# Norms of keys and queries per token in a gated delta-rule mixer, and the last weight slots in halves

**Profile.** How to read it: one execution, slowest core, us unless ns; L and a number is a source line. 1 busy time by engine, 2 the same in 40 slices (tenths; PEclk the granted TensorE clock), 3 DMA queues, 4 the chain that set the end, 5 groups by cost and what they waited for, 6 DMA issues and landing times.

```text
span 2501.7 us, 39527 instructions
## 1 busy us (share of the span) xinstructions
PE 2408.7 (96%) x16102; PEld 2122.2 (85%) x16102; DVE 1860.3 (74%) x2179; ACT 1416.6 (57%) x1578; POOL 0.2 (0%) x4
## 2 busy tenths in 40 slices
PE   7999999999999999999999998999999999999997
PEld 7999989889998898876998875788888888888786
DVE  7665755577657554785555785889999999989888
ACT  4555543445545433433343432678888888777665
POOL 0000000000000000000000000000000000000000
PEclk9999999999999999999999998999999999999999
DMA  6333465343344553413443412899999999999897
GB/s 250 135 119 137 148 236 200 145 165 124 121 148 168 220 199 141 168 69 135 186 191 120 165 35 102 319 367 396 420 420 419 421 420 416 386 350 363 334 351 285
DMA packets 105300, 593.40 MB, mean 237 GB/s; under 512 B 17440, under 2 KB 17824, under 8 KB 48800
## 3 DMA queue, kind: packets, MB, share of 16 engines
q1 hardware_dynamic: 95888, 585.40, 60.8%
q10 hardware_dynamic: 9232, 5.47, 0.8%
HBM read 589.79 MB, written 1.05 MB: 236 GB/s over the span
## 4 chain that ended last, share of the span: by engine, by line
PE 76%; DVE 16%; issue 4%; ACT 3%; DMA 1%; DVEq 0%; ACTq 0%; POOLq 0%; PEldq 0%; SPq 0%
PE bank L2593 22%; PE bank L628 21%; PE bank L913 13%; DVE wlo L718 6%; PE bank L1779 5%; PE bank L1181 2%; DVE ring_lo L887 2%; PE bank L1196 1%; ACT whi L712 1%; DVE big L3071 1%; PE bank L1986 1%; PE bank L2534 1%; PE bank L2624 1%; DMA ring<-in_stream 1%; PE bank L2030 1%
## 5 line engine op out<-in xcount | busy, mean ns | idle before, releaser
L718 DVE TENSOR_TENSOR wlo<-ring,whi 128x2048 fp32r<-128x2048 f32 x428 | 972.1, 2286 | 102.2 <-ACT whi L712 100.0
L712 ACT ACTIVATE whi<-ring 128x2048 fp32r<-128x2048 f32 x431 | 818.8, 1910 | 84.9 <-PE bank L2593 53.9
L2593 PE MATMUL bank<-whi,xhi 128*128 128x256 f32 (+1 forms) x1344 | 407.9, 329 | 5.1 <-POOLq L3083 2.0
L2593 PE MATMUL bank<-wlo,xhi 128*128 128x256 f32 (+1 forms) x1344 | 394.1, 318 | 0.0
L887 DVE TENSOR_TENSOR ring_lo<-ring,slot_hi 128x1024 fp32r<-128x1024 f32 x160 | 192.4, 1222 | 136.8 <-ACT slot_hi L864 125.6
L2593 PEld LDWEIGHTS bank<-whi,xhi 128*128 128x128 f32 x1344 | 255.2, 190 | 37.0 <-DVE wlo L718 17.5
L2593 PEld LDWEIGHTS bank<-wlo,xhi 128*128 128x128 f32 x1344 | 256.0, 190 | 17.0
L628 PE MATMUL bank<-xhi,whi 128*128 128x256 f32 x864 | 245.9, 285 | 2.5 <-DVE xlo L590 1.3
L628 PE MATMUL bank<-xlo,whi 128*128 128x256 f32 x864 | 245.7, 284 | 0.0
L628 PE MATMUL bank<-xhi,wlo 128*128 128x256 f32 x864 | 245.7, 284 | 0.0
L864 ACT ACTIVATE slot_hi<-ring 128x1024 fp32r<-128x1024 f32 x160 | 166.5, 1052 | 110.0 <-PE bank L913 79.7
(11 more groups left out here) (532 smaller groups left out, 4435.1 us busy)
## 6 DMA issues: line engine op xcount, KB each, us to landing
ring<-in_stream SPq DMA_DIRECT2D x555, 1024.0 KB, 7.4
par<-in_par ACTq DMA_DIRECT2D x2, 2048.0 KB, 10.0
con<-in_con SPq DMA_DIRECT2D x1, 1216.0 KB, 11.4
X<-in_x SPq DMA_DIRECT2D x2, 512.0 KB, 4.0
out_y<-X SPq DMA_DIRECT2D x2, 512.0 KB, 2.6
par<-in_par ACTq DMA_DIRECT2D x2, 448.0 KB, 6.2
par<-in_par ACTq DMA_DIRECT2D x2, 157.5 KB, 4.3
con<-in_con SPq DMA_DIRECT2D x1, 64.0 KB, 5.0
```

Of the source, the lines that this page charges most:

```text
L712: act.activation(whi[:, place_of(tag, k), :], src, ACT.Copy).then_inc(act_done, AC.step(tag + f".w{k}"))
L718: v.tensor_tensor(wlo[:, at, :], src, whi[:, at, :].bitcast(F32), ALU.subtract).then_inc(slots_split, 1)
L2593: mm = pe.matmul(out, left, right, start=start and i == 0, stop=stop and i == len(pairs) - 1)
```

**Old kernel.**

- time before, median of 3 runs: 2504.18 us (2502.64 to 2508.89)
- the profiled execution's own time: 2503.51 us
- span of its trace: 2501.7 us
- granted TensorE clock, mean: 0.986
- busy: TensorE / VectorE / ScalarE: 96% / 74% / 57%
- projections of both mixers (first and last start): 995.8 to 1474.5 us

**Reference program.**

```python
def l2norm(t):
    return t * lax.rsqrt(jnp.sum(t * t, -1, keepdims=True) + L2_EPS)

# in gated_deltanet
    qkv = jax.nn.silu(causal_depthwise_conv(jnp.concatenate([q, k, v], -1), sc_w))
    q, k, v = l2norm(heads(q)), l2norm(heads(k)), heads(v)
    beta = jax.nn.sigmoid(b_logit)
    g = -jnp.exp(a_log) * jax.nn.softplus(a_logit + dt_bias)
    o = chunk_gated_delta_rule(q, k, v, g, beta)
    o = o * lax.rsqrt(jnp.mean(o * o, -1, keepdims=True) + RMS_EPS) * on_g
    o = o * jax.nn.silu(heads(z))

# in chunk_gated_delta_rule: chunks of 64 tokens, 4 heads of 128
    q = q * (Dk ** -0.5)
    kb = k * beta[..., None]
    vb = v * beta[..., None]
    decay = jnp.exp(jnp.where(causal, g[..., :, None] - g[..., None, :], -jnp.inf))
    lower = jnp.where(strict, jnp.einsum('bhncd,bhnjd->bhncj', kb, k) * decay, 0.0)
    rhs = jnp.concatenate([vb, kb * jnp.exp(g)[..., None]], axis=-1)
    sol = lax.linalg.triangular_solve(eye + lower, rhs, left_side=True, lower=True, unit_diagonal=True)
    attn = jnp.einsum('bhncd,bhnjd->bhncj', q, k) * decay
    # then four steps of the state: q * exp(g), k * exp(g_last - g), u, w, attn
```

**Modification.** The keys' squares and the queries' squares are now summed into columns, with tokens on partitions. The keys' inverse norms go into the decay factors, into the factors of the two token-major key tiles, and, by one broadcast of beta over the norm, into the other operand of the key products. The queries stay unnormalised until the output: there their inverse norms, with the factor 1/sqrt(128), are taken into the mean square and into the scale of the output norm. Slots 10 and 11 are projected in halves at other places, and the last 16 long taps have moved. The core of the diff:

```diff
 mix_tensor
             spread(2, 0, "bcg")
+            for n in range(5, 8):
+                project(n)
+            def token_sums(name, at):
...
+                        mm = pe.matmul(PS[5][:, col:col + 1], y[:, h, t * P:(t + 1) * P], c("ones")[:, 0:1], start=True,
+                                       stop=True)
...
+            token_sums("k", 0)
+            pe.wait_ge(vec_done, VE.at(tag + "e.lo"))
+            broadcast((2, 3), 0, "bce")
+            project(8)
+            pe.wait_ge(vec_done, VE.at(tag + "kcol"))
...
+            mm.then_inc(pe_done, PE.step(tag + "kr"))
+            project(9)
+            pe.wait_ge(vec_done, VE.at(tag + "kr.lo"))
             broadcast((0, 1), 1, "bcb")
-            for n in range(5, 9):
-                project(n)
...
-                    mm = pe.matmul(PS[5][0:4, n * T:(n + 1) * T], hot[:, 3 - h:7 - h], y[:, h, :],
-                                   start=(h == 0), stop=(h == 3))
-            project(9)
-            pe.wait_ge(vec_done, VE.at(tag + "kq.lo"))
-            broadcast((4, 5), 0, "bck")
-            broadcast((2, 3), 1, "bcq")
-            project(10)
-            pe.wait_ge(vec_done, VE.at(tag + "kq"))
+            token_sums("q", 8)
+            project_half(10, w10, 0)
+            pe.wait_ge(vec_done, VE.at(tag + "kb"))
             for i, src in enumerate((kbT, dq)):
...
-            broadcast((4, 5), 0, "bce")
-            project_half(11, w11, 0)
-            pe.wait_ge(vec_done, VE.at(tag + "qg"))
+            pe.wait_ge(act_done, AC.at(tag + "l2q"))
             turn_tokens((4, 5), dk, "trk")
-            project_half(11, w11, 1).then_inc(slots_used, 1)
+            project_half(10, w10, 1).then_inc(slots_used, 1)
...
             turn(1, 4, mNT[:, 1, :], "N")
+            project_half(11, w11, 0)
             for t in range(NT):
...
                 per_head(t, 3 * t, mN[:, t, :], mNT[:, t, :], "N2T")
+            project_half(11, w11, 1).then_inc(slots_used, 1)
 mix_scalar
+                if n == 7:
+                    act.activation(knorm, PS[5][:, 0:8], ACT.Sqrt, bias=eps_rms[:, 0:1])
...
-            act.activation(norms, PS[5][0:4, :], ACT.Sqrt, bias=eps_rms[0:4, 0:1])
...
+            act.activation(qnorm, PS[5][:, 8:16], ACT.Sqrt, bias=eps_rms[:, 0:1])
 mix_vector
             short_conv(6)
+            taps(5)
+            v.reciprocal(knorm, knorm)
+            v.tensor_tensor(kcol..., small[:, 88:112]..., knorm..., ALU.mult)
+            short_conv(7)
+            v.tensor_tensor(flat(ET), flat(ET), knorm.unsqueeze(2).to_broadcast([P, NT * 4, CHUNK]), ALU.mult)
             taps(3)
-            taps(2)
-            short_conv(7)
-            taps(3)
-            taps(8)
-            v.reciprocal(norms, norms)
-            v.tensor_tensor(row_both[32:36, :, :], norms..., row_both[0:4, :, :]..., ALU.subtract)
+            v.tensor_tensor(row_both[32:36, 1, :], PS[5][0:4, P:P + T], row_both[0:4, 1, :]..., ALU.subtract)
             short_conv(8)
-                v.tensor_tensor(dkf[:, half], dkf[:, half], PS[4 + i][:, :], ALU.mult)
+            taps(4)
...
-                v.scalar_tensor_tensor(out=dqf[:, half], in0=dqf[:, half], scalar=float(P) ** -0.5, in1=PS[2 + i][:, :],
-                                       op0=ALU.mult, op1=ALU.mult)
-            short_conv(9)
-            taps(6)
+            taps(4)
...
             VE.mark(tag + "kdec")
-            taps(3)
+            short_conv(9)
+            v.reciprocal(qscale[:, 0:8], qnorm)
...
+            taps(2)
...
                  .then_inc(vec_done, VE.step(tag + f"IN2{t}"))
-            taps(3)
+            taps(4)
...
             masked(0)
+            taps(3)
...
+                if lev == 0:
+                    taps(62 - 46 - 2 - 4 - 3)
...
+                v.tensor_tensor(ss, ss, qscale[:, 8 + 4 * t:12 + 4 * t], ALU.mult)
...
+                v.tensor_tensor(rn, rn, qscale[:, 4 * t:4 * t + 4], ALU.mult)
```

More of the change, by code:

```diff
@@ L1730, in build @@
         both = attn[:, 0, 0:KD * 36].rearrange("p (k n) -> p k n", n=36)
-        hot = sb("hot", [P, 7])
+        lazy = small[:, 144:200]
+        knorm, qnorm, kcol, qscale = lazy[:, 0:8], lazy[:, 8:16], lazy[:, 16:40], lazy[:, 40:56]
         nw = fm(10396, 4)
@@ L1852, in mix_tensor @@
             spread(2, 0, "bcg")
+            for n in range(5, 8):
+                project(n)
+            def token_sums(name, at):
+                y = sq[name][:, :, :].rearrange("p t n -> p (t n)").rearrange("p (b t) -> p b t", t=T)
+                for t in range(NT):
+                    for h in range(4):
+                        col = at + t * 4 + h
+                        mm = pe.matmul(PS[5][:, col:col + 1], y[:, h, t * P:(t + 1) * P], c("ones")[:, 0:1], start=True,
+                                       stop=True)
+                mm.then_inc(pe_done, PE.step(tag + "ss" + name))
+            pe.wait_ge(act_done, AC.at(tag + "sq5"))
+            token_sums("k", 0)
[3 more added lines that the diff above has]
+            pe.wait_ge(vec_done, VE.at(tag + "kcol"))
+            for t in range(NT):
+                mm = pe.transpose(PS[5][0:4, (t + 1) * P:(t + 2) * P], kcol[:, t * 4:t * 4 + 4], ident)
+            mm.then_inc(pe_done, PE.step(tag + "kr"))
+            project(9)
+            pe.wait_ge(vec_done, VE.at(tag + "kr.lo"))
             broadcast((0, 1), 1, "bcb")
-            for n in range(5, 9):
-                project(n)
             pe.wait_ge(act_done, AC.at(tag + "sq7"))
-            for n, name in enumerate("kq"):
-                y = sq[name][:, :, :].rearrange("p t n -> p (t n)").rearrange("p (b t) -> p b t", t=T)
-                for h in range(4):
-                    mm = pe.matmul(PS[5][0:4, n * T:(n + 1) * T], hot[:, 3 - h:7 - h], y[:, h, :],
-                                   start=(h == 0), stop=(h == 3))
-            mm.then_inc(pe_done, PE.step(tag + "ssq"))
-            project(9)
-            pe.wait_ge(vec_done, VE.at(tag + "kq.lo"))
-            broadcast((4, 5), 0, "bck")
-            broadcast((2, 3), 1, "bcq")
-            project(10)
-            pe.wait_ge(vec_done, VE.at(tag + "kq"))
+            token_sums("q", 8)
+            w10 = rg.take(pe).rearrange("p (k n) -> p k n", n=UNIT)
+            pe.wait_ge(act_done, AC.at(tag + "ev8"))
+            project_half(10, w10, 0)
+            pe.wait_ge(vec_done, VE.at(tag + "kb"))
             for i, src in enumerate((kbT, dq)):
@@ L1878, in mix_tensor @@
                 mm.then_inc(pe_done, PE.step(tag + f"kk{i}"))
-            pe.wait_ge(vec_done, VE.at(tag + "e.lo"))
-            broadcast((4, 5), 0, "bce")
-            w11 = rg.take(pe).rearrange("p (k n) -> p k n", n=UNIT)
-            pe.wait_ge(act_done, AC.at(tag + "ev9"))
-            project_half(11, w11, 0)
-            pe.wait_ge(vec_done, VE.at(tag + "qg"))
+            pe.wait_ge(act_done, AC.at(tag + "l2q"))
             turn_tokens((4, 5), dk, "trk")
-            project_half(11, w11, 1).then_inc(slots_used, 1)
+            project_half(10, w10, 1).then_inc(slots_used, 1)
             pe.wait_ge(vec_done, VE.at(tag + "attn"))
@@ L1893, in mix_tensor @@
             turn(1, 4, mNT[:, 1, :], "N")
+            w11 = rg.take(pe).rearrange("p (k n) -> p k n", n=UNIT)
+            pe.wait_ge(act_done, AC.at(tag + "ev9"))
+            project_half(11, w11, 0)
             for t in range(NT):
@@ L2112, in mix_scalar @@
             act.activation(rows[5][:, 0:4], rows[5][:, 0:4], ACT.Exp).then_inc(act_done, AC.step(tag + "rows"))
-            act.activation(row_both[0:4, :, :], smb[0:4, 0:2 * T].rearrange("p (j t) -> p j t", j=2), ACT.Copy)\
-               .then_inc(act_done, AC.step(tag + "gb.hi"))
+            act.activation(row_both[0:4, 0, :], rows[0], ACT.Copy).then_inc(act_done, AC.step(tag + "gb.hi"))
             evac(3)
@@ L2118, in mix_scalar @@
                 first_tap(n)
+                if n == 7:
+                    act.wait_ge(pe_done, PE.at(tag + "ssk"))
+                    act.activation(knorm, PS[5][:, 0:8], ACT.Sqrt, bias=eps_rms[:, 0:1])\
+                       .then_inc(act_done, AC.step(tag + "l2k"))
                 silu(n)
+                if n == 4:
+                    act.wait_ge(pe_done, PE.at(tag + "bcg"))
+                    act.activation(row_both[0:4, 0, :], rows[4], ACT.Copy).then_inc(act_done, AC.step(tag + "e.hi"))
                 if n == 5:
@@ L2124, in mix_scalar @@
             first_tap(8)
[L2125 to L2130, removed]
+            act.wait_ge(pe_done, PE.at(tag + "kr"))
+            act.activation(row_both[0:4, 1, :], PS[5][0:4, P:P + T], ACT.Copy).then_inc(act_done, AC.step(tag + "kr.hi"))
             silu(8)
@@ L2133, in mix_scalar @@
             first_tap(9)
-            act.wait_ge(pe_done, PE.at(tag + "bcq"))
-            act.activation(row_both[0:4, 0, :], rows[4], ACT.Copy).then_inc(act_done, AC.step(tag + "e.hi"))
+            act.wait_ge(pe_done, PE.at(tag + "ssq"))
```

(89 more changed lines are left out.)

**After the run.**

| | before | after |
|---|---|---|
| median of 5 runs | 2503.76 us | 2518.26 us |
| all runs | 2502.64 to 2508.89 | 2515.65 to 2521.39 |
| the profiled execution's own time | 2503.51 us | 2515.65 us |
| span of its trace | 2501.7 us | 2513.6 us |
| granted TensorE clock, mean | 0.986 | 0.983 |

The account below looks back on a forecast made before the run. TensorE and VectorE were taken as both nearly full in the second block's mixers. A subtraction 1 to 2 us earlier and 0.4 us more tail left 1.3 us per mixer, 2.6 in two: 2501.5 us, between 2491 and 2511.

Parts of the forecast that it names:

- TensorE reaches the chain 8 to 10 us sooner, with half of slot 11 then inside the chain: Ahead of the chain's first step: TensorE should arrive 8 to 10 us sooner, with half of slot 11 moved inside.
- The wait ahead of the key transposes and the slow half slot behind it go: On TensorE: the 2.47 us wait and the 5.00 us half slot should go, key products no longer awaiting query norms.
- The lead is waited off: In the chain: TensorE, arriving 8 to 10 us sooner, has nothing left to do ahead of the second level and waits.
- The seven taps take 5.7 us ahead of the subtraction: On VectorE, right ahead of the subtraction opening the chain's second level: seven taps at 0.82 us each, 5.7 us.
- Following VectorE step by step, the subtraction comes 1 to 2 us earlier: VectorE's instructions up to the subtraction opening the chain's second level: followed in order, it was to come 1 to 2 us earlier.
- 5 per mixer: VectorE's work in each mixer: estimated 5 us less, from reciprocal, products and norm rows lost against smaller work gained.
- The new sums cost half: On TensorE: two sums of 1.89 us become sixteen one-column products, estimated at 1 us each half.
- The square roots on ScalarE hold the keys' norms back: At the keys' norms: ScalarE's extra square roots delay them, part of the slower case near 2508 us.
- the rival: Strongest way to slower: TensorE's wait lowers its clock, square roots delay norms; 2 us per mixer lost, near 2508; chance 0.16.
- The lower clock: On TensorE in the chain: a new wait of over 5 us lowers its clock, within the case near 2508 us.
- Scaling by query norms adds 0.4 us to each tail: At the tail of each mixer: scaling by query norms was to add about 0.4 us.

**Why the prediction was wrong.**

The forecast was 2501.5 us, no change to speak of; measured were 2518.26 us. The main cause is the place of seven taps of the long convolution: 5.6 us of VectorE's work right ahead of the subtraction that opens the second level of the triangular inverse. They kept TensorE waiting for 5.79 us in each mixer, where it had waited 0.25, and the level behind ran at a lower clock, in 8.6 us instead of 5.8 in the second mixer and 8.3 in the first. With the seven taps moved ahead of the chain the changed kernel took 2504.17 us, as the kernel before; with seven taps put at that place in the kernel before it took 2524.07.

Point by point:

- **TensorE reaches the chain 8 to 10 us sooner, with half of slot 11 then inside the chain: the number right, the place wrong.** It came sooner by 10.2 us in the second mixer (95.4 against 105.6 us from its start). But both halves of slot 11, 3.65 and 3.67 us, had moved from ahead of the chain into it, so that 7.3 us of the 10.2 were the same work at a later place.
- **The wait ahead of the key transposes and the slow half slot behind it go: right, but another slow stretch came.** That wait of 2.47 us is gone, and the half slot took 3.62 instead of 5.00. In each mixer, though, a projection beside the new sums ran at a lower clock: in the first the half slot behind the queries' sums (5.20 us, clock 0.70), in the second the slot behind the keys' sums (8.81 instead of 7.17, clock 0.81). With the seven taps moved ahead of the chain, these two took 3.70 and 7.17, so the order of the matmuls alone doesn't bring it; what does wasn't isolated.
- **The lead is waited off: right.** The 2.9 us that were left of it went nearly whole: TensorE waited 1.05 us for a copy by ScalarE, which had slot 11 to evacuate first, and 1.26 for VectorE. At the first level 0.7 us of lead remained.
- **The seven taps take 5.7 us ahead of the subtraction: right.** They took 5.63 in the timeline.
- **Following VectorE step by step, the subtraction comes 1 to 2 us earlier: this step failed.** It came 4.9 us later in the second mixer (121.9 against 117.0 us from its start) and 4.5 later in the first. VectorE did lose work, 8.1 us in the whole kernel by the page; the forecast had 5 per mixer. But it did not run through. From slot 6's short convolution to the subtraction it waited 11.8 us (1.92 for the root of the keys' norms, 4.00 for the key row, 0.85, 2.08, 0.18, 1.93, 0.51 and 0.33 for TensorE), and 11.8 in the first mixer too, against 1.7 us of such waits before. Every one of them stands ahead of the seven taps. The work that would have filled the two longest had been moved behind them. In the kernel that took 2504.17 us five of the taps stand in the wait for the key row and two in the wait of 2.08; there the subtraction came 3.1 us earlier than in the kernel before. The lower clock beside the new sums lengthened these waits too: where the slot ahead of the key row ran at the full clock, in the first mixer, the wait for that row was 2.35 and not 4.00, and where the half slot behind the queries' sums was slow, the wait of 0.85 was 2.53.
- **The new sums cost half: wrong by size.** The sums of squares were priced at 1 us a half and measured 1.84 and 1.95 us in the second mixer, as much as the 1.89 before: eight matmuls of one column took as long as four of 256 columns.
- **The square roots on ScalarE hold the keys' norms back: right, it was part of the rival.** A table load of 1.28 us stands ahead of the root of 0.27, and VectorE waited 1.92. The Trainium skill, "ScalarE activation tables: per-element evaluation and per-set limits", section "What a function is on this engine", puts such a load between two functions of different sets at 1283 ns, and the 1.28 us here agree.
- **The lower clock: named, and left at the wrong weight.** The rival had the wait lower the clock, with 2 us lost per mixer on balance, near 2508 us; slower by over 0.3% had a chance of 0.16. Measured is 14 us of loss. The clock of the second level alone cost about 2.5 us per mixer: with the wait filled by matmuls that nothing reads, that level was back at 5.8 us, from 8.6, and the kernel took 2513.03 us, 5.2 less (the intervals of the two overlap). The Trainium skill, "TensorE: Matmul & The Clock Gate", section "Part 1: The HAM clock gate", has idle time take the clock from 2.4 to 1.2 GHz and activity give it back; the filled wait agrees.
- **Scaling by query norms adds 0.4 us to each tail: not seen.** In the second mixer the stretch from the first product behind the chain to the output projection, with the scaling in it, took 31.8 us before and after (1497.62 to 1529.40, and 1510.57 to 1542.35). In the first it took 33.3 against 31.8, with a lower clock in it (0.66 from 1137 to 1142).

Per mixer, the sum reads in the second: 5.6 us for the wait of the first level, 2.7 for the slower second level, less the 0.7 of lead that was left: 7.6 us at the third level, where 130.9 us from its start stand against 123.3. The first mixer lost 4.5 up to the second level, 6.9 up to the first product behind the chain, and 1.6 more in the slow stretch behind it. Of these 8.5 us 5.8 were left when the second mixer began (379.1 us after the first, against 373.3), and 13.4 in all where the second mixer's chain ends; the spans differ by 11.9. What came back in the dense feed-forward and behind the mixers wasn't followed.

And why did the rest of the change, with the taps out of the chain, gain nothing? The chain did end earlier: 125.3 us from the start of the second mixer against 128.4. The 3.2 us went again behind it, where the same matmuls with the same waits ran at a lower clock, until the last part of the convolution's output began at 149.0 against 148.9. In the first mixer the chain ended 1.1 us earlier (125.1 against 126.2), and the stretch behind it took 23.7 us against 20.5. That is where the gain of these two traces went; what makes the clock fall there wasn't isolated. Nor is a balance of a few us over the whole kernel to be read from single traces: the first mixer begins between 991.9 and 995.8 us in the six of them, though the change leaves the work of the layers ahead of it alone.

**What to carry to other kernels.**

Filler work belongs into a wait that the trace shows, not behind it. When engines take turns in a chain, a filler must be shorter than the other engine's work in the same turn: seven taps, 5.6 us, against 1.4 us of TensorE's work left in that turn held TensorE up by over 5 us, in the kernel before as in the changed one. And when the start of a chain moves ahead, recount the waits of the engine that was to profit: work saved ahead of a wait is paid out as waiting.

**What the runs showed of the hardware.**

A wait of TensorE cost more than its length here: behind 5.79 us of it, groups of eight 64x64 matmuls in fp32 started 0.85 us apart instead of 0.47. With the same wait filled by matmuls they started 0.47 us apart again. A low clock stood behind shorter waits too: behind 2.47 us in the kernel before the half slot took 5.00 us at a granted clock of 0.72, and behind 2.49 us in the changed kernel with slot 11 ahead of the chain such a group took 1.12 us instead of 0.68. Behind a wait of 1.26 us it kept its 0.68. And a low clock came without a longer wait. With the taps out of the chain, the stretch behind the chain had waits of 0.31, 0.78 and 0.79 us, as the kernel before had them, and still the second of the two stages below was granted 0.57 (window and length, then the busy time of TensorE, its weight loads, VectorE, ScalarE and GpSimd, then clock, DMA share and GB/s):

```profile
1492.30:1500.00 7.70, 6.11 (x80) 5.40 (x80) 6.34 (x10) 2.76 (x5) 0.00 (x0) 1.00 0.01 2
1500.00:1508.00 8.00, 7.71 (x49) 6.98 (x49) 2.31 (x7) 1.85 (x2) 0.00 (x0) 0.57 0.00 0
```

In the kernel before, with the same work, both stages had the full clock:

```profile
1497.60:1505.30 7.70, 6.11 (x80) 5.39 (x80) 6.33 (x10) 2.77 (x5) 0.00 (x0) 1.00 0.01 2
1505.30:1510.00 4.70, 4.40 (x48) 4.03 (x48) 2.04 (x7) 1.15 (x2) 0.00 (x0) 1.00 0.00 0
```

This stretch has short waits between small matmuls. Six kernels were traced (before, after, and four variants of them), two mixers each. In these twelve mixers it ran at the full clock four times and lower eight times, at a cost of up to 3.2 us. So a difference of 3 us per mixer is not to be put down to the code without a look at the clock.
